# At the start of each feed-forward layer: the second tile's transposes behind one more product, and the first activation ahead of the second tile's evacuation

## The edit

Three lists are reordered, and nothing is added or removed. On PE, `turn_x` of tile 1 moves behind the `gate_up` of the second half of tile 0. On ACT and on DVE, the first `silu` and the first `made` (of tile 0) move ahead of `back()`, the evacuation of tile 1. All of it stands in the three `ffn` functions, so it acts once in each of the eight FFNs.

```diff
@@ PE: ffn @@
                 s0 = take()
                 x_ready(c, 0, 0)
                 gate_up(s0, 0, 0)
-                turn_x(c, 1, src)
                 s1 = take(1)
                 x_ready(c, 0, 1)
                 gate_up(s1, 1, 0).then_inc(gu_ready, 1)
+                turn_x(c, 1, src)
                 x_ready(c, 1, 0)
                 used(gate_up(s0, 0, 1))
                 x_ready(c, 1, 1)
@@ ACT: ffn @@
                 ahead(b + 3)
+                silu(0, 0, None)
                 back()
-                silu(0, 0, None)
                 ahead(b + 4)
                 silu(0, 1, b + 1)
@@ DVE: ffn @@
                 ahead(b + 3)
+                made(0, 0)
                 back()
-                made(0, 0)
                 ahead(b + 4)
                 made(0, 1)
```

## The program it belongs to

```python
# first block, layer l (T = 256, D_MODEL = 1024, D_FF = 2816)
h = modulated_norm(x, norm_g[l, 0], sh1, sc1)
x = x + 0.5 * g1 * swiglu(h, ffn_wg[l, 0], ffn_wu[l, 0], ffn_wd[l, 0])
h = modulated_norm(x, norm_g[l, 1], sh2, sc2)
x = x + g2 * mixer(h)
h = modulated_norm(x, norm_g[l, 2], sh3, sc3)
x = x + 0.5 * g3 * swiglu(h, ffn_wg[l, 1], ffn_wu[l, 1], ffn_wd[l, 1])

# second block, layer l
h = layer_norm(DEEPNORM_ALPHA * h + 0.5 * swiglu_2(h, ffn1_w_gate[l], ffn1_w_up[l], ffn1_w_down[l]), ...)
h = layer_norm(DEEPNORM_ALPHA * h + hybrid_mixer(h, ...), ...)
h = layer_norm(DEEPNORM_ALPHA * h + 0.5 * swiglu_2(h, ffn2_w_gate[l], ffn2_w_up[l], ffn2_w_down[l]), ...)

def swiglu_2(x, w_gate, w_up, w_down):
    return (jax.nn.silu(x @ w_gate) * (x @ w_up)) @ w_down
```

## Where the time went without the edit

| | |
|---|---|
| time, median of 3 runs | 2713.48 us (2710.37 to 2715.11) |
| profiled execution, its own time | 2710.37 us |
| its span | 2708.7 us |
| mean granted TensorE clock | 0.945 of full speed |
| PE busy | 2450.0 us (90%) |
| PE weight loads busy | 2081.0 us (77%) |
| DVE busy | 1630.2 us (60%) |
| ACT busy | 1078.7 us (40%) |
| GpSimd busy | 441.3 us (16%) |
| DMA | 479.20 MB, mean 177 GB/s |

### One profiled run, no edit

The page is one execution under the profiler, slowest core; times in us unless marked ns, Lnnn a source line. Parts: engine busy times, 40 slices in busy tenths (PEclk is TensorE's granted clock), DMA queues, the critical chain, the costliest instruction groups (busy, mean ns, idle before and its releaser), DMA issues.

```text
span 2708.7 us, 35986 instructions
## 1 busy us (share of the span) xinstructions
PE 2450.0 (90%) x12991; PEld 2081.0 (77%) x12991; DVE 1630.2 (60%) x1736; ACT 1078.7 (40%) x1219; POOL 441.3 (16%) x553
## 2 busy tenths in 40 slices
PE   3997879999998899999898798899999898898998
PEld 2776857777878788888798796788788888876786
DVE  7887347887775554545557553644645666544545
ACT  3334334334443444444343333444344433333343
POOL 3110201101102000100019800000100049600000
PEclk9998879999998999999999897999999899897999
DMA  8994319968954466556332341456555341432554
GB/s 298 339 346 154 125 33 324 340 218 281 313 197 144 138 200 202 164 189 220 92 114 90 100 152 63 161 189 209 159 188 188 122 122 46 142 109 87 178 187 154
DMA packets 336990, 479.20 MB, mean 177 GB/s; under 512 B 19867, under 2 KB 280314, under 8 KB 336874
## 3 DMA queue, kind: packets, MB, share of 16 engines
q1 hardware_dynamic: 313114, 393.97, 44.4%
q0 software_dynamic: 23760, 83.69, 8.4%
HBM read 476.55 MB, written 1.05 MB: 176 GB/s over the span
## 4 chain that ended last, share of the span: by engine, by line
issue 50%; PE 21%; POOL 7%; DVE 6%; DMA 6%; POOLq 5%; DVEq 4%; ACT 1%; ACTq 0%
PE ps L877 7%; PE ps L878 6%; PE ps L879 6%; DVEq L2016 3%; POOLq L842 3%; POOL silu_g L841 3%; DMA probs<-in_w_ada_dram 2%; POOLq L846 2%; POOL diag L845 2%; DMA out_sb<-in_w_ada_dram 2%; DVE w_lo L1920 2%; DMA spare<-in_w_ada_dram 1%; DVE mix_mem L2028 1%; POOL n_rstd L677 1%; POOL rstd L671 1%
## 5 line engine op out<-in xcount | busy, mean ns | idle before, releaser
L1920 DVE TENSOR_TENSOR w_lo<-raw,w_hi 128x2048 fp32r<-128x2048 f32 (+1 forms) x368 | 825.2, 2244 | 483.3 <-ACT w_hi L1521 480.0
L1521 ACT ACTIVATE w_hi<-raw 128x2048 fp32r<-128x2048 f32 (+1 forms) x368 | 689.0, 1873 | 403.0 <-PE ps L879 374.7
L877 PE MATMUL ps<-w_hi,x_hi 128*128 128x512 f32 x1424 | 570.3, 400 | 12.0 <-DVE x_lo L1932 11.1
L879 PE MATMUL ps<-w_hi,x_lo 128*128 128x512 f32 x1424 | 559.2, 393 | 0.0
L878 PE MATMUL ps<-w_lo,x_hi 128*128 128x512 f32 x1424 | 558.6, 392 | 0.0
L877 PE MATMUL ps<-x_hi,w_hi 128*128 128x256 f32 (+1 forms) x1152 | 343.7, 298 | 26.3 <-DVE x_lo L1932 15.8
L878 PE MATMUL ps<-x_lo,w_hi 128*128 128x256 f32 (+1 forms) x1152 | 335.2, 291 | 0.0
L879 PE MATMUL ps<-x_hi,w_lo 128*128 128x256 f32 (+1 forms) x1152 | 334.6, 290 | 0.0
L877 PEld LDWEIGHTS ps<-w_hi,x_hi 128*128 128x128 f32 x1424 | 270.6, 190 | 68.5 <-issue 13.3
L879 PEld LDWEIGHTS ps<-w_hi,x_lo 128*128 128x128 f32 x1424 | 269.7, 189 | 58.2
L878 PEld LDWEIGHTS ps<-w_lo,x_hi 128*128 128x128 f32 x1424 | 270.5, 190 | 54.4 <-issue 0.7
(11 more groups left out here) (388 smaller groups left out, 3058.1 us busy)
## 6 DMA issues: line engine op xcount, KB each, us to landing
raw<-in_w_in_dram SPq DMA_DIRECT2D x96, 512.0 KB, 4.6
raw<-in_ffn_w_gate_dram SPq DMA_DIRECT2D x90, 512.0 KB, 4.0
raw<-in_ffn_w_up_dram SPq DMA_DIRECT2D x90, 512.0 KB, 4.9
raw<-in_ffn_wg_dram SPq DMA_DIRECT2D x88, 512.0 KB, 5.0
raw<-in_ffn_wu_dram SPq DMA_DIRECT2D x88, 512.0 KB, 6.3
raw<-in_ffn_wd_dram SPq DMA_DIRECT2D x80, 512.0 KB, 4.8
raw<-in_ffn_w_down_dram SPq DMA_DIRECT2D x80, 512.0 KB, 3.9
spare<-in_w_ada_dram POOLq DMA_DIRECT2D x51, 512.0 KB, 5.9
```

What stands on the lines that cost most here:

```text
L877: pe.matmul(dst, wh, vh, start=start, stop=False, skip_group_check=True)
L879: return pe.matmul(dst, wl, vh, start=False, stop=stop_, skip_group_check=True)
L1521: f(w_hi[s][:, 0:n], raw[s][:, 0:n], ACT.Copy).then_inc(hi_ready, 1)
L1920: v.tensor_tensor(w_lo[s][:, 0:n], raw[s][:, 0:n], w_hi[s][:, 0:n].bitcast(F32), ALU.subtract)\
```

## Measured

Change in run time: +0.54%.

The changed kernel takes 2727.31 us (median of 5 runs, 2723.43 to 2731.46) against 2713.48 us: a ratio of 1.0054, 95% interval 1.0042 to 1.0065. It is about 14 us slower. So the traces show 21 us of difference where the medians show 14. How the traces split it holds for these two executions.

What follows compares the result with a forecast made beforehand. PE, busy 90% of the span, was taken as the bound where it waits for tile 1. Six FFNs losing 0.4 us plus up to 1.3 us, two near 0: at most 10 us, taken as 7, giving 2720.5 us, range 2712 to 2729.

Steps and rivals of the forecast that it cites:

- Moving the product only exchanges waits: FFN 3, tile 1: PE trades the 5.57 us wait before the transposes for one behind them, as x_lo comes late.
- The hid operation in front of x_lo costs 0.4 us: On DVE at tile 1: hid, 0.41 us, goes ahead of x_lo and makes it later, in six FFNs.
- FFNs 5 and 7 gain 1.3 us by the order: There x_lo comes earlier, which saves 1.3 us, about what a slow start takes back, so both come out near 0.
- The slow start costs at most 1.3 us per FFN: Tile 1's product, behind a new idle stretch of some 4 us: the 1.2 GHz start, no longer hidden, costs up to 1.3 us.
- All FFNs are alike: PE's wait for tile 1, read in FFN 3, was taken for six FFNs, losing 0.4 us of order and up to 1.3 us of clock.
- The way to the other side: Two shorter waits keep the clock at full speed; all eight FFNs gain about 1 us each, 2706 us; faster by over 0.2%: chance 0.08.

## Review

### Why the prediction was right on the direction and half the size

**The main cause.** The loss comes from PE's new order: with PE's list alone changed the kernel took 2727.6 us, the same as with the whole change (2727.3 us). The larger part is the clock. Tile 1's product at the start of each feed-forward layer (FFN) is 24 matmuls that nothing hides. Over the eight FFNs it took 45.5 us before and 62.3 us after, with 71 matmuls at about 0.43 us each in place of 0.23 us; in FFN 3 the granted clock beside them was 0.50, its 1.2 GHz level, after a wait on PE. When spare matmuls filled the waits of the changed kernel, the real work was hardly earlier, the product took 47.6 us, and the time fell to 2717.1 us, a ratio of 1.0012 in place of 1.0054: 9 to 11 us came back. The same filling in the kernel before gave about 2 us (ratio 0.9993, 0.9983 to 1.0002). So some 7 to 9 us of the 14 are the clock, and the change brought them. The rest, about 5 to 7 us by the times and 2 to 3 us in the traces (one execution each), stays with the order. The intervals of the ratios, 2 to 3 us to each side, don't allow a finer split.

**Moving the product only exchanges waits: right.** The prediction said that PE would trade the wait ahead of the transposes for one behind them, as the first x_lo of tile 1 (the low part of its transposed features, which the next product needs) stands on DVE behind w_lo (the low part of a weight chunk, a conversion of 2.29 us). In FFN 3 the wait ahead of them went from 5.57 to 1.26 us, and a wait of 4.91 us came behind. With that conversion moved behind the making of tile 1's x, the changed kernel took 2711.8 us, a ratio of 1.0001, and the wait in FFN 3 was 2.27 us. That shows the conversion to be what lengthened the wait. It doesn't show that PE's order is then free, as the kernel before was not run with its conversion moved.

**The hid operation in front of x_lo costs 0.4 us: right in the trace, too small to time.** The prediction put the 0.41 us of hid, the first activation's product on DVE, on top of the new wait. In FFN 3 x was made in 6.18 us instead of 5.84 us, and with PE's half alone in 5.85 us. The whole time of that kernel wasn't lower.

**FFNs 5 and 7 gain 1.3 us by the order: right.** There x_lo had been ready before PE came to it. Their time from the transposes to tile 1's product fell by 1.30 and 1.49 us.

**The slow start costs at most 1.3 us per FFN: wrong, and the main error.** It was sized from the 12 matmuls behind the transposes of the kernel before, a stretch in which the clock rose again midway. Behind the new wait up to 13 of the product's 24 matmuls ran slow, and the product took 2.9 us longer in FFNs 1, 3 and 7 and 3.0 us in FFN 5. The sum was 16.8 us in the trace, 2.4 us for each of the seven FFNs that had it, where the forecast had at most 1.3. So FFNs 5 and 7, taken as even, lost 1.8 and 1.4 us.

**All FFNs are alike: wrong for FFNs 0 and 4.** The forecast read a start where PE waited for tile 1. In FFN 0 both tiles are there, and there was no wait to move the product into:

```profile
50.74 1.03 PE L905 MATMUL ps<-ident,diag 128*128 128x128 f32 x8
```

In the timeline of the kernel before, this row of transposes has no idle time in front. After the change the transposes start 8.26 us after tile 0's first matmul in place of 4.70 us, and a wait of 2.44 us stands behind them:

```profile
54.70 1.04 PE L905 MATMUL ps<-ident,diag 128*128 128x128 f32 x8
...
58.18 0.50 PE L877 MATMUL ps<-w_hi,x_hi 128*128 128x512 f32 x1 [2.44 <-DVE x_lo L1932]
```

FFN 0 alone lost 5.2 us in the trace. Not all of that is the order: 7 matmuls of tile 1's product ran slow, and 12 of tile 0's where it had been 8. With PE's list alone changed, FFN 0's product ran at full speed (5.78 us), and the same stretch of time was 2.2 us longer than before. In FFN 4, too, PE had no wait ahead of the transposes; it lost 1.0 us, with no slow matmul. The forecast's order terms nearly cancel, six losses of 0.4 us against two gains of 1.3 us, while the order cost 2 to 3 us in the traces and 5 to 7 us by the times. So the forecast of 7 us came from the right mechanism with the clock's term at about half its size and the FFNs that had no wait left out; the measured 2727.3 us lies near the upper end of its range.

**The way to the other side didn't happen.** Two shorter waits did not keep the clock up: in FFN 5 PE waited 2.15 and 2.47 us in place of 4.86 us, and 13 matmuls of the product were slow.

The Trainium skill, page "TensorE: Matmul & The Clock Gate", section "Wait — 56ns, not 53.3ns?", gives 426.7 ns from one cold matmul of 512 columns to the next and 215.7 ns for warm ones. The trace agrees for the cold ones, at 1.28 us for three; its warm ones take 0.68 us for three, 227 ns, a little more than the page's figure, and the measurement decides. The section "HAM oscillation — how this bites in real kernels" of the same page describes a loop in which the wait between bursts of matmuls puts the clock back each time, and advises to order the loop so that the engine stays at the high clock. The traces agree that the clock falls with such waits (0.57 over 946 to 950 us in FFN 3 of the changed kernel, with PE idle); here the waits were filled and not removed, and 9 to 11 us came back.

### What to carry to other kernels

Before moving work on PE into a wait, look at what the wait becomes: if the next operand is late on another engine's list, the wait only moves, and the engine that makes it (here the 2.29 us conversion ahead of x_lo) is where to look for the time. A wait on PE can also leave a slow start behind it, so it matters what runs there: work that stands beside another engine's chain hides the slow clock, and work on the critical path pays for it. Check each place where a change acts: the two that had no wait ahead of the moved work, FFNs 0 and 4, had nothing to gain and lost 5.2 and 1.0 us.

### What the runs showed of the hardware that was not expected

- Spare matmuls can pay for themselves. 114 of them in waits took the changed kernel from a ratio of 1.0054 to 1.0012, with the granted clock at 1.00 in FFN 3's product where it had been 0.50.
- Waits of a like length were followed by different numbers of slow matmuls in the product: 13 behind 4.91 us, 6 behind 4.57 us in the same FFN of the kernel with PE's half alone, and 12 behind 2.48 us in FFN 7 of the changed kernel. A cost per wait is better given as a range.
- The clock can fall when the wait is already over. In FFN 2 of the kernel before with its wait filled, PE stood idle for 2.19 us up to 628.19 us, and the granted clock read 1.00 through it and until 629 us; it was 0.71 from 629 to 630 us and 0.50 from 630 us on, with PE at work.
